# Four buffers of probabilities and four of turned ones in a decoder layer on 8 cores

**Profiler page.** How to read it: one execution, slowest core, us unless ns; L and a number is a source line. 1 busy time by engine, 2 the same in 40 slices (tenths; PEclk the granted TensorE clock), 3 DMA queues, 4 the chain that set the end, 5 groups by cost and what they waited for, 6 DMA issues and landing times.

```text
span 216.9 us, 4335 instructions; the slowest of 8 cores (215.9 to 216.9 us)
## 1 busy us (share of the span) xinstructions
PE 207.8 (96%) x1349; PEld 141.0 (65%) x1349; DVE 89.5 (41%) x166; ACT 78.6 (36%) x161; POOL 38.7 (18%) x61
## 2 busy tenths in 40 slices
PE   6799999999999999999999999998999999999991
PEld 2699988866877788866588667775333334456770
DVE  2699854863764734646356293312101001010101
ACT  2988345354656554226245242220130010400002
POOL 6599823500050500010100201000000000000000
PEclk9999999999999999999999999999999999999999
DMA  5999999999999999465999999999999999999701
GB/s 135 269 297 285 313 321 326 335 341 327 319 332 345 323 322 324 181 184 156 286 294 334 311 304 344 338 335 335 300 341 325 311 342 337 341 336 321 273 9 48
DMA packets 20501, 62.90 MB, mean 290 GB/s; under 512 B 2304, under 2 KB 4608, under 8 KB 20480
## 3 DMA queue, kind: packets, MB, share of 16 engines
q1 hardware_dynamic: 20160, 61.98, 88.6%
q0 software_dynamic: 176, 0.52, 1.0%
q10 hardware_dynamic: 144, 0.13, 0.2%
HBM read 62.36 MB, written 0.26 MB: 289 GB/s over the span
## 4 chain that ended last, share of the span: by engine, by line
PE 93%; DMA 2%; ACT 1%; issue 1%; DVE 1%; ACTq 0%; DVEq 0%
PE bank L1302 37%; PE bank L1294 12%; PE bank L1296 12%; PE bank L1295 12%; PE bank L1309 5%; PE bank L1361 4%; PE bank L1547 2%; DMA head<-in_head 2%; PE bank L1518 2%; PE bank L1363 2%; PE bank L1605 1%; PE bank L1513 1%; PE bank L1316 1%; PE bank L1589 0%; PE bank L1425 0%
## 5 line engine op out<-in xcount | busy, mean ns | idle before, releaser
L1010 DVE SCALAR_TENSOR_TENSOR w_halves<-w_raw,head,w_halves 128x512 fp32r<-128x512 f32 (+2 forms) x37 | 27.2, 757 | 19.6 <-ACT w_halves L776 19.3
L776 ACT ACTIVATE w_halves<-w_raw,head 128x512 fp32r<-128x512 f32 (+2 forms) x37 | 22.6, 632 | 11.6 <-PE bank L1296 4.6
L1294 PE MATMUL bank<-w_halves,xt 128*128 128x512 f32 (+1 forms) x60 | 21.1, 352 | 0.4 <-DVE w_halves L1010 0.4
L657 POOL TENSOR_TENSOR stat<-stat,neg_half 128x1 f32<-128x1 f32 (+3 forms) x8 | 5.8, 720 | 84.8 <-DVE stat L1258 36.1
L1295 PE MATMUL bank<-w_halves,xt 128*128 128x512 f32 (+1 forms) x60 | 20.8, 347 | 0.0
L1296 PE MATMUL bank<-w_halves,xt 128*128 128x512 f32 (+1 forms) x60 | 20.8, 347 | 0.0
L1133 DVE SCALAR_TENSOR_TENSOR hidden<-bank,stat,silu 128x512 f32<-128x512 f32 (+1 forms) x3 | 2.1, 707 | 33.7 <-PE bank L1302 33.7
L1302 PE MATMUL bank<-w_raw,h_t 128*64 128x512 f32 (+1 forms) x64 | 14.2, 574 | 0.0
L1294 PEld LDWEIGHTS bank<-w_halves,xt 128*128 128x128 f32 x60 | 11.3, 189 | 2.5 <-issue 1.1
L1294 PE MATMUL bank<-xt,w_halves 128*128 128x512 f32 x32 | 12.8, 400 | 0.0
L1296 PE MATMUL bank<-xt,w_halves 128*128 128x512 f32 x32 | 12.6, 394 | 0.0
(11 more groups left out here) (291 smaller groups left out, 397.2 us busy)
## 6 DMA issues: line engine op xcount, KB each, us to landing
w_raw<-in_w SPq DMA_DIRECT2D x49, 512.0 KB, 17.3
late_x<-in_w SPq DMA_DIRECT2D x19, 512.0 KB, 10.9
w_raw<-in_w SPq DMA_DIRECT2D x10, 384.0 KB, 13.0
late_km<-in_w SPq DMA_DIRECT2D x4, 512.0 KB, 12.0
late_vm<-in_w SPq DMA_DIRECT2D x4, 512.0 KB, 13.6
x_raw<-in_xt SPq DMA_DIRECT2D x7, 256.0 KB, 6.6
first_x_raw<-in_w SPq DMA_DIRECT2D x3, 512.0 KB, 17.3
late_mem<-in_w SPq DMA_DIRECT2D x3, 512.0 KB, 12.1
```

The lines of the kernel that those rows point to most:

```text
L657: return pool.tensor_tensor(dst, src, neg_half[:, 0:src.shape[1]], ALU.pow)
L776: act.activation(halves(n)[0], raw(n), ACT.Copy, scale=gains[:, g:g + 1]).then_inc(w_hi, 1)
L1010: dve.scalar_tensor_tensor(lo, raw(n), gains[:, g:g + 1], hi.bitcast(F32), ALU.mult, ALU.subtract).then_inc(w_lo, 1)
L1294: pe.matmul(dst, lhs[0], rhs[0], start=first, stop=False, skip_group_check=True)
```

**Timings so far.**

| what | value |
|---|---|
| time, median of 3 runs (lowest to highest) | 218.62 us (218.21 to 219.32) |
| profiled execution, its own time | 218.48 us |
| its span on the slowest core | 216.9 us (215.9 to 216.9 over the cores) |
| TensorE busy | 207.8 us, 96% of the span |
| VectorE, ScalarE, GpSimd busy | 89.5, 78.6, 38.7 us |
| granted TensorE clock, mean of a core | 0.993 to 1.000 |
| moved from HBM | 62.36 MB read |

**Reference program.**

```python
def _forgetting_attention(q, k, v, log_f):        # MLA is the same without cum
    s = jnp.einsum('bqhd,bkhd->bhqk', qb, k).astype(jnp.float32) * scale
    s = s + (cum_q.transpose(0, 2, 1)[:, :, :, None] - cum_k[:, :, None, :])
    s = jnp.where(_causal_mask(i, seq), s, -jnp.inf)
    p = jax.nn.softmax(s, axis=-1).astype(v.dtype)
    return jnp.einsum('bhqk,bkhd->bqhd', p, v)
...
merged = jnp.concatenate([_rmsnorm(o_mla, mla_g), _rmsnorm(o_fox, fox_g)], axis=-1)
return merged @ w_out
...
h = h + _memory_cross_attention(_rmsnorm(h, mem_q_norm_g[l]), mem, mem_kv_norm_g[l], ...)
h = h + _swiglu(_rmsnorm(h, ffn_norm_g[l]), w_gate[l], w_up[l], w_down[l])
```

**Change tried.**

`probs` and `probs_t` get four buffers each, and a step waits for the one four places before it instead of two. The order of the steps changes around each attention: the turnings of pairs 2 and 3 stand together ahead of the four weighted sums, which stand together; the second piece of `uk` comes behind them; the four pieces of `wof` stand together, and `mem stats` and `mem row` are moved.

```diff
+SCORES = 4
...
 STEPS += [("PT", FOX, 0), ("PT", FOX, 1), ("exp", FOX, 1)] + gemm("vf", 5) + take("vf") + gemm("uk", 0, 1)
-  + [("krT",), ("ckv row",)]
-STEPS += attend(FOX, 0) + [("PT", FOX, 2)] + attend(FOX, 1) + [("PT", FOX, 3)] + gemm("uk", 1) + attend(FOX, 2) + attend(FOX, 3)
-STEPS += take("uk") + [("PV out", FOX)] + gemm("uv", 0, 1) + [("mixT", FOX), ("ssq", FOX), ("S", MLA, 0), ("exp", MLA, 0)]
-STEPS += gemm("uv", 1) + take("uv") + [("S", MLA, 1), ("PT", MLA, 0), ("PT", MLA, 1), ("exp", MLA, 1)] + gemm("wof", 0, 2)
-STEPS += [("mem stats",)] + attend(MLA, 0) + attend(MLA, 1)
-STEPS += gemm("wof", 2) + [("PT", MLA, 2)] + take("wof") + gemm("mk", 0, 1) + [("PT", MLA, 3)] + attend(MLA, 2) + [("mem row",)]
-STEPS += gemm("mk", 1, 2) + attend(MLA, 3) + [("PV out", MLA)] + gemm("mk", 2, 5) + [("mixT", MLA), ("ssq", MLA)] + gemm("mk", 5, 6)
+STEPS += [("PT", FOX, 2), ("PT", FOX, 3), ("krT",), ("ckv row",)] + attend(FOX, 0) + attend(FOX, 1) + attend(FOX, 2) + attend(FOX, 3)
+STEPS += [("PV out", FOX)] + gemm("uk", 1) + take("uk") + [("mixT", FOX), ("ssq", FOX)] + gemm("uv", 0, 1)
+STEPS += [("S", MLA, 0), ("exp", MLA, 0)]
+STEPS += gemm("uv", 1) + take("uv") + [("S", MLA, 1), ("PT", MLA, 0), ("PT", MLA, 1), ("exp", MLA, 1), ("mem stats",)]
+STEPS += gemm("wof") + take("wof") + [("PT", MLA, 2), ("PT", MLA, 3), ("mem row",)] + gemm("mk", 0, 1)
+STEPS += attend(MLA, 0) + attend(MLA, 1) + attend(MLA, 2) + attend(MLA, 3) + [("PV out", MLA)] + gemm("mk", 1, 4)
+STEPS += [("mixT", MLA), ("ssq", MLA)] + gemm("mk", 4, 6)
...
-                        if s >= 2:
-                            act.wait_ge(*filled(("PT", FOX if s - 2 < PAIRS else MLA, (s - 2) % PAIRS)))
-                        exponentials(key, s, probs[:, s % 2, :], bank[use[key][0]][:, :]).then_inc(read(key, "ACT"), 1)
+                        if s >= SCORES:
+                            act.wait_ge(*filled(("PT", FOX if s - SCORES < PAIRS else MLA, (s - SCORES) % PAIRS)))
+                        exponentials(key, s, probs[s % SCORES][:, :], bank[use[key][0]][:, :]).then_inc(read(key, "ACT"), 1)
...
-                        if s >= 2:
-                            act.wait_ge(*pv_over(s - 2))
-                        act.activation(probs_t[:, s % 2, :, :], src[:, :].rearrange("p (c n) -> p c n", c=NT),
+                        if s >= SCORES:
+                            act.wait_ge(*pv_over(s - SCORES))
+                        act.activation(probs_t[s % SCORES][:, :, :], src[:, :].rearrange("p (c n) -> p c n", c=NT),
```

More of the change, by code:

```diff
@@ L95 @@
 STEPS += gemm("vf", 2, 3) + [("S", FOX, 0), ("exp", FOX, 0)] + gemm("vf", 3, 4) + [("mem", 1)] + gemm("vf", 4, 5) + [("S", FOX, 1)]
-STEPS += [("PT", FOX, 0), ("PT", FOX, 1), ("exp", FOX, 1)] + gemm("vf", 5) + take("vf") + gemm("uk", 0, 1) + [("krT",), ("ckv row",)]
-STEPS += attend(FOX, 0) + [("PT", FOX, 2)] + attend(FOX, 1) + [("PT", FOX, 3)] + gemm("uk", 1) + attend(FOX, 2) + attend(FOX, 3)
-STEPS += take("uk") + [("PV out", FOX)] + gemm("uv", 0, 1) + [("mixT", FOX), ("ssq", FOX), ("S", MLA, 0), ("exp", MLA, 0)]
-STEPS += gemm("uv", 1) + take("uv") + [("S", MLA, 1), ("PT", MLA, 0), ("PT", MLA, 1), ("exp", MLA, 1)] + gemm("wof", 0, 2)
-STEPS += [("mem stats",)] + attend(MLA, 0) + attend(MLA, 1)
-STEPS += gemm("wof", 2) + [("PT", MLA, 2)] + take("wof") + gemm("mk", 0, 1) + [("PT", MLA, 3)] + attend(MLA, 2) + [("mem row",)]
-STEPS += gemm("mk", 1, 2) + attend(MLA, 3) + [("PV out", MLA)] + gemm("mk", 2, 5) + [("mixT", MLA), ("ssq", MLA)] + gemm("mk", 5, 6)
+STEPS += [("PT", FOX, 0), ("PT", FOX, 1), ("exp", FOX, 1)] + gemm("vf", 5) + take("vf") + gemm("uk", 0, 1)
+STEPS += [("PT", FOX, 2), ("PT", FOX, 3), ("krT",), ("ckv row",)] + attend(FOX, 0) + attend(FOX, 1) + attend(FOX, 2) + attend(FOX, 3)
[5 more added lines that the diff above has]
+STEPS += [("mixT", MLA), ("ssq", MLA)] + gemm("mk", 4, 6)
 STEPS += gemm("mk", 6, 7) + gemm("wom0") + take("wom0") + gemm("wom1", 0, 3) + [("hT", 0, 0)] + gemm("wom1", 3) + take("wom1")
@@ L423, in build @@
         h_t = sb("h_t", [P, 4, P], F32, z)
+        probs_t2 = sb("probs_t2", [P, NT, P], F32, z)
         z = zone(4 * kb)
@@ L429, in build @@
                                           for i, n in enumerate(("z", "abs", "exp", "ln", "log")))
-        probs = sb("probs", [P, 2, HALF], F32, z)
+        probs = [sb(f"probs{i}", [P, HALF], F32, z + 2 * kb * i) for i in range(2)]
         hidden = sb("hidden", [P, 2, HALF], F32, z)
@@ L436, in build @@
         kr_rot = sb("kr_rot", [P, NT, ROPE], F32, z + 2 * kb + 640)
-        probs_t = sb("probs_t", [P, 2, NT, P], F32, z)
+        probs_t = [sb(f"probs_t{i}", [P, NT, P], F32, z + 2 * kb * i) for i in range(2)]
         z = zone(2 * kb)
@@ L454, in build @@
         mo_t = sb("mo_t", [P, 2, P], F32, z + 3 * kb)
+        probs += [sb(f"probs{i}", [P, HALF], F32, z + 2 * kb * (i - 2)) for i in range(2, SCORES)]
         z = zone(2 * kb)
@@ L469, in build @@
         mem_row = sb("mem_row", [P, MEM], F32, z)
+        probs_t += [probs_t2, sb("probs_t3", [P, NT, P])]
         ident = sb("ident", [P, P])
@@ L974, in _ @@
                         act.wait_ge(*taken(step, "DVE"))
-                        ins = exponentials(step, s, probs[:, 0, u * MEM:(u + 1) * MEM],
+                        ins = exponentials(step, s, probs[0][:, u * MEM:(u + 1) * MEM],
                                            bank[use[step][0]][:, u * MEM:(u + 1) * MEM])
@@ L979, in _ @@
                     src = full(step)
-                    act.activation(probs_t[:, 0, :, :], src[:, :].rearrange("p (c n) -> p c n", c=4),
+                    act.activation(probs_t[0][:, :, :], src[:, :].rearrange("p (c n) -> p c n", c=4),
                                    ACT.Copy).then_inc(read(step, "ACT"), 1)
@@ L1221, in _ @@
                         src = full(step)
-                        if s >= 2:
-                            dve.wait_ge(*pv_over(s - 2))
-                        dve.tensor_copy(probs_t[:, s % 2, :, :],
+                        if s >= SCORES:
+                            dve.wait_ge(*pv_over(s - SCORES))
+                        dve.tensor_copy(probs_t[s % SCORES][:, :, :],
                                         src[:, :].rearrange("p (c n) -> p c n", c=NT)).then_inc(read(step, "DVE"), 1)
@@ L1268, in _ @@
                     link(dve.reciprocal(row_inv[:, c], row_sum[:, c]))
-                    both = probs[:, 0, :].rearrange("p (h n) -> p h n", h=2)
+                    both = probs[0][:, :].rearrange("p (h n) -> p h n", h=2)
                     dve.tensor_tensor(both, both, row_inv[:, c].unsqueeze(2).to_broadcast([P, 2, MEM]),
@@ L1530, in _ @@
                     pe.wait_ge(*taken(("S", fam, i // 2, i % 2), "ACT"))
-                    transposes(dst, [probs[:, s % 2, c * P:(c + 1) * P] for c in range(NT)]).then_inc(full(step), 1)
+                    transposes(dst, [probs[s % SCORES][:, c * P:(c + 1) * P] for c in range(NT)]).then_inc(full(step), 1)
                 elif kind == "PV":
@@ L1546, in _ @@
                             ss = slice(s * OWN, (s + 1) * OWN)
-                            mm = pe.matmul(dst[ss, i * HD:(i + 1) * HD], probs_t[:, number % 2, t, ss],
+                            mm = pe.matmul(dst[ss, i * HD:(i + 1) * HD], probs_t[number % SCORES][:, t, ss],
                                            v[:, t, head * HD:(head + 1) * HD], start=t == 0, stop=t == NT - 1,
@@ L1594, in _ @@
                     pe.wait_ge(mem_probs, 1)
-                    transposes(dst, [probs[:, 0, c * P:(c + 1) * P] for c in range(4)]).then_inc(full(step), 1)
+                    transposes(dst, [probs[0][:, c * P:(c + 1) * P] for c in range(4)]).then_inc(full(step), 1)
                 elif kind == "MPV":
@@ L1604, in _ @@
                                 head = 2 * s + h
-                                mm = pe.matmul(heads[h][:, ss], mv[:, m, head * P:(head + 1) * P], probs_t[:, 0, 2 * h + m, ss],
+                                mm = pe.matmul(heads[h][:, ss], mv[:, m, head * P:(head + 1) * P], probs_t[0][:, 2 * h + m, ss],
                                                start=m == 0 and s == 0, stop=m == NM - 1, skip_group_check=True)
```

**Predicted.** The prediction took TensorE to bound the kernel: 0.32 and 0.17 us at the forgetting attention, 0.32 and 0.17 us at MLA and perhaps 0.1 us from wof, together 1.1 us, giving 217.5 us, range 216.9 to 218.9.

**Effect.** New time over old: 0.9945, so faster.

| what | before | after |
|---|---|---|
| time, median of 9 runs (lowest to highest) | 218.62 us (218.21 to 219.52) | 217.50 us (217.05 to 218.38) |
| ratio after to before, 95% interval | | 0.9945 [0.9928, 0.9962] |
| span of the profiled execution, slowest core | 216.9 us | 215.9 us |
| profiled core: first matmul of `uk` to the scores of MLA | 13.16 us | 12.80 us |
| from there to the first turnings of MLA's probabilities | 6.15 us | 6.06 us |

The changed kernel is faster by 0.55%, between 0.38% and 0.72%. The three middle stretches are differences of starts in TensorE's timeline (for instance 120.11 - 101.37 = 18.74); they sum to 38.67 us before and 37.60 us after, 1.07 us less. Each agrees within 0.03 us over all eight cores of its kernel.

A forecast was written before the change was run, and what follows sets the result against it.

The forecast's parts named there:

- TensorE sets the time there, and it waits for nothing: Around the two attentions: TensorE holds 93% of the chain that ended last, and nothing makes it stop.
- The buffers bring nothing themselves, they only allow the order: Four extra buffers: no wait on the two old ones ends last, so they bring no time themselves.
- Forgetting attention: two joins of weighted sums, 0.32 us, and one passage from turnings to a sum, 0.17 us: Forgetting attention: stretches of 1, 1 and 2 weighted sums become one, 0.32 us; one transposes-to-sum passage goes, 0.17 us.
- MLA: two joins 0.32 us, one passage 0.17 us, `wof` 0.1 us: MLA: stretches of 2, 1 and 1 sums become one, 0.32 us; one passage goes, 0.17 us; unsplit wof perhaps 0.1 us.
- The price of a passage: TensorE, between 128x128 and 64-wide tiles: a join saves 0.16 us, a passage from transposes to a weighted sum costs 0.17 us.
- The way to the other side: Weight buffers given back later, DMA dip longer by about 1 us, new wait for turned scores 0.7 us: 219.9 us; slower 0.10.

**Why the prediction was right: passages between tile shapes.**

The main cause: TensorE bounds this kernel, and each time it leaves 128x128 work for 64-wide work and comes back it loses about 0.3 us. The changed order makes four such round trips fewer, and 38.67 us of TensorE's timeline around the attentions became 37.60 us: 1.07 us of a measured gain of 1.12 us between the medians (218.62 to 217.50 us). That it is the shape was shown by moving nothing but steps: with `wof` and the weighted sums (both 64-wide) in one run, the stretch from MLA's first turnings of probabilities to `wom0` (the MLA stretch) took 18.44 us, with four pieces of each alternating 18.43 us, with three 128-wide GEMM pieces inside it 19.49 us, and with turnings of the same number format as the run inside it 19.39 us.

The Trainium skill, TensorEngine Tiling (Array Packing), Key Properties, states that "Changing tiling mode (not just tile) drains the TensorE". The runs here agree with both halves as far as time goes: the weighted sums and `wof` change the half of the array within one shape, and alternating them costs nothing (5.45 us either way), while three round trips between shapes more cost 0.95 and 1.05 us. No row shows a drain itself.

The forecast of the time, 217.5 us, and the sum behind it, 1.08 us, came out at 217.50 and 1.07 us. The direction, the place and the mechanism were as forecast. That the sum agrees to 0.01 us is partly luck: the terms it named measured 0.84 us together, and the remaining 0.23 us is the balance of steps that it did not count. Point by point:

- *TensorE sets the time there, and it waits for nothing.* Right for the kernel before. In both kernels TensorE waited for no weight from the first `uk` matmul (82 us) to the end, and the 95.8 us behind the stretch moved by 0.06 us. Fewer microseconds on TensorE were fewer microseconds in all.
- *The buffers bring nothing themselves, they only allow the order.* Right: four buffers with the old order left the MLA stretch at 19.36 us, and the kernel was 0.22% slower, not faster. With four buffers and the old order around the forgetting attention alone, its two stretches took 13.16 and 6.15 us, as in the kernel before.
- *Forgetting attention: two joins of weighted sums, 0.32 us, and one passage from turnings to a sum, 0.17 us.* The whole part came out at 0.45 us. The joins are right: 2.32 us became 2.01 us. The other term is mis-sized: the turnings of pairs 2 and 3 fell by 0.12 us (0.58 + 0.41 to 0.87 us), and the step ahead of the first weighted sum took 0.66 us and not 0.53 us, which takes it all back. What the prediction did not count gave the rest: the scores of MLA now come right after a GEMM piece and take 1.60 us and not 1.69 us, and the second `uk` piece (2.94 to 2.90 us) and the first `uv` piece (2.86 to 2.84 us) lost a little too.
- *MLA: two joins 0.32 us, one passage 0.17 us, `wof` 0.1 us.* The sum is right, 0.59 against 0.62 us, two terms are not. The weighted sums fell from 2.22 to 2.01 us, only 0.21 us, because the first two had `wof` behind them, also 64-wide, and so had been paying no exit (0.99 us for two sums). All turnings together fell by 0.10 us (1.96 to 1.86 us). `wof` gave its 0.10 us. What the prediction did not count made up the rest: `mem stats` (0.53 to 0.43 us), `mem row` (0.18 to 0.14 us) and the `mk` pieces, which have a 64-wide step next to them less often (0.07 us).
- *The price of a passage.* Mis-sized, being treated as one number of 0.16 to 0.17 us. A round trip costs in four places: 0.09 to 0.10 us in the last 128-wide step ahead (four turnings took 0.53 us ahead of a weighted sum and 0.43 us ahead of other transposes), 0.04 to 0.05 us in the first 64-wide piece, 0.09 to 0.11 us in the last one (0.56 against 0.47 us for a weighted sum, 3.59 against 3.48 us for `wof`), and in the first step behind 0.05 us if it is turnings (0.58 against 0.53 us) or 0.10 us if it is a split GEMM, whose first matmul pays 0.08 us of that behind turnings too. Three round trips added to one 64-wide run cost 1.05 us with GEMM pieces between (0.35 us each) and 0.95 us with turnings (0.32 us each). In the change, two round trips fewer around MLA gave 0.62 us, and two around the forgetting attention 0.45 us, or 0.58 us but for the 0.13 us ahead of the first weighted sum.
- *The way to the other side: weight buffers given back later, a longer dip of the DMA, and a new wait for turned scores of 0.7 us, together 219.9 us.* The time did not come, and it does not add up either: 217.5 us with 1 us and 0.7 us on top is 219.2 us. The first half of it is there: over the eight cores the DMA moved 110 GB/s from 90 to 95 us and 224 GB/s from 95 to 100 us before, and 218 and 111 GB/s now. So the dip comes about 5 us later but is no deeper than before, and no weight was late by it. The copies of turned scores were ready: ScalarE finished that of pair 2 at 86.53 us, the sums began at 87.20 us.

Open: why the step ahead of the first weighted sum of the forgetting attention takes 0.13 us more in the new order, on every core. It is not a matter of the tile shape alone: where the granted clock was 0.81 to 0.82 around it, the step took 0.63 us in the new order (with `wof` and the sums joined, core 0) and 0.63 us in the old one (with the buffers alone, core 4), so the 0.13 us is seen only at 1.00. The weight loads of the sum also begin after 0.27 us of idle time instead of 0.17 us. By the program's plan the sums now write to the PSUM bank from which ScalarE has just copied pair 2 (its copy ends 0.67 us ahead of them); before, the bank had long been free. Whether that is what holds them no run isolated. Nor did one isolate the 0.22% of the kernel with the buffers alone. The interval of the whole, 0.38% to 0.72%, is 0.8 to 1.6 us and so holds the 1.07 us; the time alone would not have told 1.07 from 1.3 us, the timeline did.

**What to carry to other kernels.**

On a TensorE that never waits, read the differences of starts in its timeline and not its busy share: a passage between tile shapes hides inside "busy" time. Count how often the order goes between full and half-width tiles, put steps of one shape side by side whatever they compute, and spend a buffer or two if that is what the order needs; each round trip saved is worth about 0.3 us here, and the change left one more to take (`wof` right ahead of MLA's sums, 18.74 to 18.44 us). Which half-width work stands beside which is free (5.45 us either way), so a sum can be put between two `wof` pieces at no price, for instance to give another engine time for its copies; no run here gained by that. What is gained should be checked against the DMA first: here no weight was late.

**What the runs showed of the hardware.**

Between chips the time of the kernel before differed by 6%: 218.62 us and 219.56 us against 232.39 us. In the profiled executions of the four kernels that ran on the slowest, the mean granted clock of a core is 0.915 to 0.936, against 0.993 to 1.000 for the kernel before on the first chip. Not all of the span is slower. The kernel with `wof` and the sums joined, core 0, in windows (length; busy time of TensorE, weight loads, VectorE, ScalarE, GpSimd; granted clock; DMA share; GB/s):

```profile
90.00:95.00 5.00, 5.00 (x78) 4.46 (x77) 1.13 (x3) 2.25 (x5) 0.00 (x0) 0.81 0.42 120
95.00:100.00 5.00, 5.00 (x22) 4.18 (x22) 4.20 (x8) 0.72 (x1) 0.96 (x1) 0.81 0.47 191
...
105.00:115.00 10.00, 10.00 (x69) 6.41 (x69) 6.03 (x10) 5.42 (x12) 0.70 (x1) 1.00 0.85 239
```

TensorE was busy throughout, at 0.81 of 2.4 GHz for a while and at the full 2.4 GHz right after. At 1.00 this chip is the same as the others: in the order of before, the stretch from the first turnings of MLA's probabilities to `wom0` took 19.36 us on both. The four cores of the die showed 0.81 together in both of the first two windows; in the second the other die had 1.00. The Trainium skill, TensorE: Matmul & The Clock Gate, Part 1, states a third level of 13/16 that a peak-current limiter sets for a whole die; the number 0.81 and the die in common agree with it, and what set it is not shown by these runs. By the Trainium skill, at the same place, the limiter holds that level while the load lasts; here the clock was back at 1.00 from 105 us on with TensorE busy all along, and in the profiled executions on the two other chips all eight cores had 0.993 to 1.000 on average. For this kernel the measurement decides. For a study of parts of a microsecond this decides where to look: a stretch whose clock is 1.00 on some core can be compared across chips to 0.01 us, the time of the whole kernel can't.
